# Products of the sample step's cached keys with the query: on VectorE or on GpSimd

### What is the reference?

```python
def _strided_partial(q, kv_all, buf_len, dilation):
    ...
    k = kv[:, :, :, 0]
    v = kv[:, :, :, 1]
    sc = jnp.einsum('nqhgd,nqkhd->nqhgk', q.astype(jnp.float32), k) * (HEAD_DIM ** -0.5)
    ...
    p = jnp.exp(sc - m[..., None])
    den = p.sum(-1)
    o = jnp.einsum('nqhgk,nqkhd->nqhgd', p, v)
    return m, den, o
...
def _sample_layer(x, kv_a_cache, kv_b_cache, w_in, sinks, w_o, ln_g, ln_b):
    ...
    parts = [_strided_partial(qa[:, :, :, None], all_a, buf_a, d) for _, d in DILATED_CONFIGS]
    oa = _merge(parts)
    ...
    ob = _merge([_strided_partial(qbg, all_b, buf_b, 1)], sink)
```

### What does the change do?

The multiplication of both kinds of items is issued by GpSimd, in a new function that is called in each step behind GpSimd's loads. VectorE keeps the sum over the row, and waits for a new counter of products. Loads that wait until a query or key tile has been read wait for that counter.

```diff
--- before.py
+++ after.py
@@ -425,6 +425,7 @@
     m_so = tally("s_kv_rows_out", 16)
     m_sd = tally("s_dve")
     m_sa = tally("s_act")
+    m_si = tally("s_products")
 
     m_masks = tally("masks_in", 16)
     m_ones = tally("ones_set")
@@ -600,7 +601,7 @@
             m_sd.add((w, 0))
             m_sd.add((w, 1))
         if kind in ("item", "itemB"):
-            m_sd.add((w, 0))
+            m_si.add(w)
             m_sd.add((w, 1))
         if kind == "fu":
             m_sd.add((w, 0))
@@ -1302,24 +1303,16 @@
         elif kind == "item":
             g, d = n // 3, n % 3
             k, q = sk[n % 3], sq[g % 2]
-            e.wait_ge(m_sk[n % 3].sem, m_sk[n % 3].at[n])
-            if d == 0:
-                e.wait_ge(m_sq[g % 2].sem, m_sq[g % 2].at[g])
-                if g >= 2:
-                    e.wait_ge(m_sa.sem, m_sa.at[(("ex", g - 2), 0)])
-            e.tensor_tensor(out=k, in0=q, in1=k, op=ALU.mult).then_inc(m_sd.sem, 1)
-            e.wait_ge(m_sd.sem, at[(w, 0)])
+            if d == 0 and g >= 2:
+                e.wait_ge(m_sa.sem, m_sa.at[(("ex", g - 2), 0)])
+            e.wait_ge(m_si.sem, m_si.at[w])
             e.tensor_reduce(out=s24[g % 2][:, 8 * d:8 * d + 8], in_=k.rearrange("p n (h d) -> p (n h) d", h=2), axis=AX.X, op=ALU.add).then_inc(m_sd.sem, 1)
         elif kind == "itemB":
             g, i = n // 4, n % 4
             k, q = skB[g % 2], sqB[n % 2]
-            e.wait_ge(m_sqb[n % 2].sem, m_sqb[n % 2].at[n])
-            if i == 0:
-                e.wait_ge(m_skb[g % 2].sem, m_skb[g % 2].at[g])
-                if g >= 2:
-                    e.wait_ge(m_sa.sem, m_sa.at[(("exB", g - 2), 0)])
-            e.tensor_tensor(out=q, in0=q, in1=k, op=ALU.mult).then_inc(m_sd.sem, 1)
-            e.wait_ge(m_sd.sem, at[(w, 0)])
+            if i == 0 and g >= 2:
+                e.wait_ge(m_sa.sem, m_sa.at[(("exB", g - 2), 0)])
+            e.wait_ge(m_si.sem, m_si.at[w])
             e.tensor_reduce(out=s32[g % 2][:, 8 * i:8 * i + 8], in_=q.rearrange("p n (h d) -> p (n h) d", h=2), axis=AX.X, op=ALU.add).then_inc(m_sd.sem, 1)
         elif kind == "fu":
             e.wait_ge(m_sd.sem, at[(LASTSP if n == "A" else ("SPB", 0, 3, 0), 1)])
@@ -1495,6 +1488,22 @@
                 e.wait_ge(m_un.sem, m_un.at[("BG", 3, 1, 0)])
             e.dma_start(out=svB[g % 2], in_=d_cb[4 * g:4 * g + 4, :, 128:256].rearrange("n k c -> k n c")).then_inc(m_svb[g % 2].sem, 16)
 
+    def pool_product(e, w):
+
+        kind, n = w[0], w[-1]
+        if kind == "item":
+            g, d = n // 3, n % 3
+            e.wait_ge(m_sk[n % 3].sem, m_sk[n % 3].at[n])
+            if d == 0:
+                e.wait_ge(m_sq[g % 2].sem, m_sq[g % 2].at[g])
+            e.tensor_tensor(out=sk[n % 3], in0=sq[g % 2], in1=sk[n % 3], op=ALU.mult).then_inc(m_si.sem, 1)
+        elif kind == "itemB":
+            g, i = n // 4, n % 4
+            e.wait_ge(m_sqb[n % 2].sem, m_sqb[n % 2].at[n])
+            if i == 0:
+                e.wait_ge(m_skb[g % 2].sem, m_skb[g % 2].at[g])
+            e.tensor_tensor(out=sqB[n % 2], in0=sqB[n % 2], in1=skB[g % 2], op=ALU.mult).then_inc(m_si.sem, 1)
+
     def pool_main(e):
         e.dma_start(out=xsT, in_=d_xsT.rearrange("p (k n) -> p k n", k=8)).then_inc(m_xs.sem, 16)
         e.dma_start(out=wR, in_=d_wR.rearrange("p (k f) -> p k f", k=8)).then_inc(m_wR.sem, 16)
@@ -1514,6 +1523,7 @@
             pool_weights(e, i)
             for w in pieces(i):
                 pool_piece(e, w)
+                pool_product(e, w)
 
 
     def sp_unit(e, u):
@@ -1648,7 +1658,7 @@
             if n % 4 == 0:
                 e.wait_ge(m_tq.sem, m_tq.at[n // 4])
             if n >= 2:
-                e.wait_ge(m_sd.sem, m_sd.at[(("item", 3 * n - 4), 0)])
+                e.wait_ge(m_si.sem, m_si.at[("item", 3 * n - 4)])
             src = t_q[0, n // 4, 4 * (n % 4):4 * (n % 4) + 4, :].rearrange("n c -> (n c)").partition_broadcast(128)
             e.dma_start(out=sq[n % 2].rearrange("p n c -> p (n c)"), in_=src).then_inc(m_sq[n % 2].sem, 16)
         elif kind == "constB":
@@ -1657,7 +1667,7 @@
             e.dma_start(out=css["B"][0:NS, :], in_=dc["cs_s"][:, :]).then_inc(m_sct["B"].sem, 16)
         elif kind == "kB":
             if n >= 2:
-                e.wait_ge(m_sd.sem, m_sd.at[(("itemB", 4 * n - 5), 0)])
+                e.wait_ge(m_si.sem, m_si.at[("itemB", 4 * n - 5)])
             elif n == 0:
                 e.wait_ge(m_un.sem, m_un.at[("BG", 3, 3, 0)])
             e.dma_start(out=skB[n % 2], in_=d_cb[4 * n:4 * n + 4, :, 0:128].rearrange("n k c -> k n c")).then_inc(m_skb[n % 2].sem, 16)
```

### What does the profiler show before the change?

How to read it: one execution, slowest core, us unless ns; L and a number is a source line. 1 busy time by engine, 2 the same in 40 slices (tenths; PEclk the granted TensorE clock), 3 DMA queues, 4 the chain that set the end, 5 groups by cost and what they waited for, 6 DMA issues and landing times.

```text
span 1100.7 us, 24781 instructions; the slowest of 8 cores (1080.3 to 1100.7 us)
## 1 busy us (share of the span) xinstructions
PE 850.8 (77%) x8788; PEld 491.3 (45%) x8788; DVE 655.0 (60%) x1314; ACT 571.8 (52%) x902; POOL 50.7 (5%) x78
## 2 busy tenths in 40 slices
PE   3488679769698798787787877888888778678775
PEld 2254436536456456463554543434443434243332
DVE  1145455756766667666464553465756677696686
ACT  0244247536556565575666446465645455455563
POOL 2000000210001010100000000000000000000000
PEclk9799979879989899897796888999999998999898
DMA  9976541677745666553431234124232545332333
GB/s 151 162 137 130 124 92 20 103 129 131 164 88 84 133 131 154 106 98 87 100 110 20 56 66 149 46 67 131 86 103 85 143 128 138 92 129 76 113 119 133
DMA packets 132211, 118.64 MB, mean 108 GB/s; under 512 B 60556, under 2 KB 113564, under 8 KB 130172
## 3 DMA queue, kind: packets, MB, share of 16 engines
q1 hardware_dynamic: 101468, 92.19, 29.7%
q0 software_dynamic: 30624, 24.88, 17.4%
HBM read 107.35 MB, written 33.64 MB: 128 GB/s over the span
## 4 chain that ended last, share of the span: by engine, by line
PE 45%; DVE 16%; ACT 13%; issue 12%; DMA 10%; SPq 3%; DVEq 1%; ACTq 0%; POOL 0%; POOLq 0%
PE ps_u L843 15%; PE ps_u L855 9%; PE ps_u L850 6%; PE ps_o L915 5%; PE scores L879 4%; ACT arena L1043 3%; PE ps_d L931 3%; ACT arena L1085 2%; DVE arena L1398 2%; DMA arena<-arena 2%; DMA t_v<-arena 2%; DMA arena<-wA 2%; DVE arena L1358 2%; DMA pkva<-arena 2%; ACT arena L1122 1%
## 5 line engine op out<-in xcount | busy, mean ns | idle before, releaser
L843 PE MATMUL ps_u<-xT_sb,arena 128*128 128x512 bf16 x1024 | 269.3, 411 | 53.6 <-DMA xT_sb<-xT 17.0
L1043 ACT ACTIVATE arena<-scores 128x1024 bf16<-128x1024 f32 (+1 forms) x236 | 239.9, 1020 | 123.7 <-PE scores L879 122.5
L1358 DVE TENSOR_TENSOR arena<-arena 128x1024 bf16<-128x1024 bf16 (+1 forms) x236 | 161.0, 683 | 147.4 <-ACT arena L1043 145.0
L855 PE MATMUL ps_u<-arena,xT_sb 128*128 128x128 bf16 x2560 | 174.6, 232 | 51.3 <-DVE arena L1184 35.2
L855 PEld LDWEIGHTS ps_u<-arena,xT_sb 128*128 128x128 bf16 x2560 | 162.4, 105 | 64.9 <-issue 61.9
L843 PEld LDWEIGHTS ps_u<-xT_sb,arena 128*128 128x128 bf16 x1024 | 98.3, 104 | 180.9 <-issue 98.9
L850 PE MATMUL ps_u<-arena 128*128 128x512 bf16 x512 | 123.9, 388 | 38.4 <-ACT arena L1017 12.7
L915 PE MATMUL ps_o<-arena 128*64 128x128 bf16 (+1 forms) x1616 | 103.7, 246 | 47.6 <-DVE arena L1358 28.5
L879 PE MATMUL scores<-arena 64*128 64x128 bf16 (+1 forms) x1616 | 112.1, 257 | 18.0 <-DMA arena<-arena 12.1
L915 PEld LDWEIGHTS ps_o<-arena 128*64 128x64 bf16 x1616 | 57.4, 115 | 116.5 <-issue 111.2
L931 PE MATMUL ps_d<-arena 128*64 128x256 bf16 (+2 forms) x904 | 99.6, 296 | 1.7
(11 more groups left out here) (147 smaller groups left out, 751.0 us busy)
## 6 DMA issues: line engine op xcount, KB each, us to landing
arena<-ca SPq DMA_DIRECT2D x48, 256.0 KB, 5.6
arena<-x SPq DMA_DIRECT2D x21, 512.0 KB, 5.1
y<-arena SPq DMA_DIRECT2D x21, 512.0 KB, 3.2
xT_sb<-xT POOLq DMA_DIRECT2D x8, 1024.0 KB, 16.6
pkva<-arena SPq DMA_DIRECT2D x32, 256.0 KB, 3.5
arena<-t_v SPq DMA_DIRECT2D x15, 512.0 KB, 5.9
arena<-ca POOLq DMA_DIRECT2D x48, 128.0 KB, 6.1
xT_sb<-x SPq DMA_DIRECT2D x11, 512.0 KB, 5.2
```

The lines of the kernel that those rows point to most:

```text
L843: mm = e.matmul(bank[:, :], lhsT=w[:, kc, c:c + 128], rhs=rhs, start=(kc == 0), stop=(kc == 7))
L855: mm = e.matmul(bank[:, r * 128:(r + 1) * 128], lhsT=xT[:, T, kc, r * 128:(r + 1) * 128], rhs=w[:, kc, c:c + 128], start=(kc == 0), stop=( ...
L1043: e.activation(out=pT[i % 2][:, :, lo:], in_=scores[i % 2][:, :, lo:], func=AF.Exp, scale=0.125).then_inc(m_ex.sem, 1)
L1358: e.tensor_tensor(out=p, in0=p, in1=m, op=ALU.mult).then_inc(m_mk.sem, 1)
```

### What were the times without the change?

| | before |
|---|---|
| median of 3 runs | 1106.76 us (1106.56 to 1108.24) |
| profiled execution: time / span of its slowest core | 1102.24 us / 1100.7 us |
| busy TensorE / VectorE / ScalarE / GpSimd | 850.8 / 655.0 / 571.8 / 50.7 us |
| chain that ended last, by engine | PE 45%, DVE 16%, ACT 13%, issue 12%, DMA 10% |
| granted TensorE clock of the slowest core | 0.903 |

### Did it help?

The edit cost 1.1% of the run time.

| | before | changed |
|---|---|---|
| median | 1107.50 us (1106.56 to 1109.52, 4 runs) | 1121.32 us |
| ratio, 95% interval | 1 | 1.0112 (1.0082 to 1.0142) |
| span of the profiled execution's slowest core | 1100.7 us | 1120.1 us |
| busy TensorE / VectorE / ScalarE / GpSimd | 850.8 / 655.0 / 571.8 / 50.7 us | 849.4 / 649.5 / 571.2 / 137.2 us |
| granted TensorE clock, mean of the 8 cores | 0.907 | 0.900 |

A forecast was written before the change was run, and what follows sets the result against it. The prediction took no engine as full where most of the change acts, the end being set by short hand-overs between TensorE, ScalarE and VectorE. Its terms, -7 + 2 + 3 = -2 us, gave 1104.5 us, range 1095 to 1116 us.

The forecast's parts named there:

- What leaves VectorE is 51 us of queue, 7 us of it at the end: VectorE's in-order queue: 64 products at 0.79 us go, 51 us; 12 us in mixer A, maybe 2 in B; gain 7 us.
- Sums start late behind GpSimd's loads, 2 us: Sums behind GpSimd's value loads: start 1 to 2 us late in a third of 16 groups, about 8 us; cost 2 us.
- GpSimd may hold up masks: 22 us of VectorE, 3 us at the end: VectorE's masks, which read two tiles: held 0.69 us at half of 64 products, 22 us; perhaps 3 us reach the end.
- The strongest way to the other side: 1.5 us a product, blocking masks throughout, 1115 us: GpSimd products of 1.5 us or more block VectorE's masks throughout: 96 us of waits replace 51, ending near 1115 us.

### Why was the prediction wrong?

The main cause: while GpSimd makes a product, it holds the VectorE operations that read two tiles of SBUF, and casts from SBUF to SBUF, and this hits masks, gate operations and key casts for which TensorE waits. Putting the products on GpSimd, with VectorE waiting for none of them, cost 24.5 us over a kernel without products (1090.23 to 1114.69 us). With products of 16 columns instead of 512 and all waits kept, the cost was nil (1089.08 us). Taking 64 products off VectorE was worth about 11 us; 24.5 less 11 is 13.5 us, and the change measured 12 to 14 us slower.

Where it is lost shows in mixer A's stage, the time from mixer A's first to its last sum over a row. With the products made but not waited for, that stage was 19.6 us longer than without products (321.1 to 340.7 us, mean of the cores). TensorE's idle time that VectorE ended rose by 13.9 us, its busy time by 3.5, and its wait for loads of cached values by 2.2.

The prediction was 1104.5 us (its terms, -2 us from 1106.76, give 1104.8) with a range to 1116; measured were 1121.32 us, slower instead of slightly faster. Its steps:

- *What leaves VectorE is 51 us of queue, 7 us of it at the end.* The direction held. Without any products the kernel took 1090.23 us at a ratio of 0.9903 (0.9866 to 0.9939), about 11 us less. The size was too small, and the place differs: the prediction took 12 us from mixer A's chain and 2 from mixer B's, before halving, and counted 345 us for mixer A's items where the stage takes 322. In the profiled execution without products mixer A's stage stayed at 321 us and mixer B's fell by 5; with tiny products they fell by 4 and 3. One execution of each does not settle the split. A line's share of the chain of waits says what was last there, not what comes back when it is removed.
- *Sums start late behind GpSimd's loads, 2 us.* With tiny products and every wait kept, the kernel was as fast as without products (ratios 0.9890 and 0.9903). The cost was not there. In the changed kernel VectorE did wait for products, 8.0 us before mixer A's sums and 12.6 before mixer B's (mean of the cores), but with tiny products, which cost nothing, it waited almost as long, 5.7 and 8.3 us, and before the change it had waited 2.4 and 5.6 us there for loads. What the wait behind the loads did do was to gather products, and this the prediction did not see: one core shows three products in a row of 3.74 us, and a mask that took 4.38 us instead of 0.69, through all three.
- *GpSimd may hold up masks: 22 us of VectorE, 3 us at the end.* This is the step that failed. The mechanism was named, and it is the one that decided, but both factors were too small. The product took 1.34 us instead of the 0.69 that was put in, and VectorE's other work grew by 38.4 us instead of 22 (its busy time 655.0 less 43.9 for the products is 611.1, measured were 649.5). And not a seventh of it reached the end but over half: 24.5 of 39 us (VectorE was busy for 612.7 us without products, and for 651.6 us with products that it did not wait for). Where 3 us were put down, the cost was 24.5. A mask or a key cast has TensorE behind it. Around one item, in every one of the eight cores, a key cast and an operation before it were held about 1 us each, and the time from one sum to the next went from 5.7 to 7.6 us. In one of them TensorE waited 2.63 us for that cast, where without products it waited 0.70.
- *The strongest way to the other side: 1.5 us a product, blocking masks throughout, 1115 us.* That was the case that came, near in its price (1.34 us), and the result lay 6 us above even that. It had been left as the unlikelier one. It set 96 us of waits against 51 us of queue, as if one us lost counted as much as one us won; measured, 39 us lost on VectorE cost 24.5 us, and 44 us won there were worth 11.

The Trainium skill, SBUF — State Buffer, section "Who interferes with whom", states that a VectorE instruction with two SBUF inputs contends with a GpSimd instruction that reads SBUF, that casts can enter a mode that does, and that `tensor_reduce` and operations with at most one SBUF input outside those modes don't. The trace agrees in each case: masks 687 to 750 ns, gate operations 681 to 758 and 690 to 755, casts 424 to 539 and 429 to 556, sums 686 to 679, the operation with a PSUM input 684 to 685. By that rule the prediction should have counted masks, gate operations and casts as held; it counted the masks alone. The Trainium skill, GPSIMD Engine Reference, section "Engine selection", calls two-input elementwise work on GpSimd about two times slower than on VectorE; here it is 1339 to 686 ns.

The granted clock played at most a small part: its mean over the cores fell from 0.907 to 0.900, and of the 16 us that mixer A's stage lost in the profiled executions (321.6 to 337.6 us), TensorE's busy time took 3.2 (267.6 to 270.8 us).

Two things stay open. Making each unread product twice cost 8 us more (1114.69 to 1122.94 us), none of it in mixer A's stage of the profiled executions, although VectorE's operations were lengthened there by another 16 us. The longest holds were gone in that run (masks up to 1.95 us instead of 4.38), because the second product waits for the first, and VectorE's waits for ScalarE in that stage were 12 us shorter; which of the two explains it was not tested. And leaving a third of mixer A's products on VectorE gave 1122.05 us, where fewer products on GpSimd should have cost less or the same. Both suggest that it matters when a product runs and not only how many there are.

That products right behind GpSimd's loads cost most is supported by the changed kernel's trace and not shown by a time. Products behind loads have 0.80 us of lengthened VectorE operations each, the others 0.39; for products that stand alone it is 1.17 and 0.38. With the loads moved behind the product, mixer A's stage took 327.6 us instead of 337.6, but the timed ratio there, 1.0088 (1.0060 to 1.0117), overlaps the 1.0112 (1.0082 to 1.0142) of the change.

### What carries over to other kernels?

Before moving elementwise work from VectorE to GpSimd, list what VectorE runs at the same time. If it is mostly operations with two SBUF inputs or SBUF casts, work on GpSimd costs VectorE time too: here 64 products of 1.34 us lengthened VectorE's other work by 38 us. This time falls on whatever is running, and that can be an operation for which TensorE waits. The sum of busy times does not show this. Look at the longest duration of the neighbour's operations (here 4376 ns against a median of 691), and not at the mean alone. In an in-order queue that also waits for loads or free tiles, short operations gather and then come as one long block.

### What did the runs show of the hardware?

- A VectorE operation can be held through several GpSimd operations in a row: a mask of 4376 ns against 3.74 us of three products. On the eight cores the longest mask was 3.1 to 4.4 us. Where each product was made twice and the second waited for the first, 0.10 to 0.15 us lay between the two, and no mask took longer than 1.95 us.
- The holding goes both ways. In the changed kernel, the products of all cores that began while a VectorE operation of the held kinds was running took 1556 ns (median of 177). Those that began while another VectorE operation or none was running took 1284 and 1267 ns (medians of 105 and 230). One such pair, with each product made twice (core 0; GpSimd's products, then the mask, held first by the first product, and then itself in front of the second):

```profile
334.69 1.27 POOL L1508 TENSOR_TENSOR arena<-arena 128x512 f32<-128x512 f32 x1
335.92 1.72 POOL L1506 TENSOR_TENSOR arena<-arena 128x512 f32<-128x512 f32 x1
...
335.02 1.48 DVE L1356 TENSOR_TENSOR arena<-arena 128x1024 bf16<-128x1024 bf16 x1 [1.00 <-ACT arena L1045]
```

- Where a product stands behind three value loads without a gap, VectorE is held already before the product's recorded start. VectorE and the TensorE operation that waits for its cast, changed kernel, core 0, with GpSimd's loads recorded from 299.53 to 301.83 us and the product from 301.82 to 303.12:

```profile
300.59 1.24 DVE L1190 TENSOR_TENSOR arena<-arena 128x64 f32<-128x64 f32 x1
301.75 0.21 DVE L1191 TENSOR_TENSOR arena<-arena 128x64 f32<-128x64 f32 x1
302.07 1.35 DVE L1196 CAST arena<-arena 128x512 bf16<-128x512 f32 x1
...
303.67 0.38 PE L801 MATMUL ps_u<-arena 128*128 128x128 bf16 x4 [2.63 <-DVE arena L1196]
```

  The same operations, with the same loads and no product, in the kernel without products:

```profile
290.57 0.23 DVE L1190 TENSOR_TENSOR arena<-arena 128x64 f32<-128x64 f32 x1
290.71 0.22 DVE L1191 TENSOR_TENSOR arena<-arena 128x64 f32<-128x64 f32 x1
291.04 0.43 DVE L1196 CAST arena<-arena 128x512 bf16<-128x512 f32 x1
...
291.72 0.38 PE L801 MATMUL ps_u<-arena 128*128 128x128 bf16 x4 [0.70 <-DVE arena L1196]
```

  One product of 1.3 us thus cost VectorE 1.9 us. The recorded spans of GpSimd are rough, so this may be a matter of where they are put; the lengthening itself, on VectorE's side, is not.
- In the lines above an operation of 64 columns, 0.23 us long by itself, is held for 1.0 us more, and a cast of 0.43 us for 0.9 us more. Masks of 0.69 us that were held at all (by more than 0.1 us, 15 a core in the changed kernel) were held for 0.8 us on average. So short operations are held about as long as large ones.
